# The first norm's squares summed by rows on ScalarE, with x loaded in column halves

### Which function is being tuned?

```python
def rmsnorm(x, g):
    ms = jnp.mean(x * x, axis=-1, keepdims=True)
    return x * lax.rsqrt(ms + EPS) * g

for l in range(DEPTH):                       # DEPTH = 2, x is (1, 512, 1024) float32
    h = rmsnorm(x, norm_mix[l])
    ... = jnp.split(h @ w_in[l], split_points, axis=-1)    # r_i, g_v, r_f, r_q, ...
    ...
```

### What was edited?

Every token tile of x (128 x 1024) is loaded as two halves of 512 columns. The first halves go out first; the second halves of tiles 0 and 2 are issued by SyncE after weight unit 0, those of tiles 1 and 3 by ScalarE. In the first layer the eight column squares, their seven sums on VectorE and the two mean products are gone. ScalarE squares each token tile's raw rows over all 1024 columns, with a running sum per partition, after the copies of k = 1 to 4, and computes the factor of each token from the four sums. VectorE multiplies the identity by each tile's factors (and by 1024), and one product with the matrix of 1/1024 spreads the factors over the partitions, from where ScalarE copies them to NS in two halves. `norm_hi` in the first layer now runs k = 0 to 5 before `values_out("r_i")`, as the second layer did already, and not k = 0 and 1. Semaphore counts of later norms shift.

```diff
 sync:
             sp.dma_start(CO[:, 0:P], consts[:, 0:P]).then_inc(p_x[0], 16)
+            for t in (0, 2):
+                sp.dma_start(Rf(2 * t, 1), x[0, t * P:(t + 1) * P, 0:512]).then_inc(p_x[t], 16)
             sp.wait_ge(p_vec, 1)
             sp.dma_start(Rf(24, 1)[0:KC, 0:P], norm_mix[0].rearrange("(a b) -> a b", b=P)).then_inc(p_x[0], 16)
-            for t in (0, 2):
-                sp.dma_start(R(2 * t, 2).rearrange("p a b -> p (a b)"), x[0, t * P:(t + 1) * P, :]).then_inc(p_x[t], 16)
...
+                    if u == 0:
+                        for t in (0, 2):
+                            sp.dma_start(Rf(2 * t + 1, 1), x[0, t * P:(t + 1) * P, 512:]).then_inc(p_x2, 16)
 tensor:
                 if L == 0:
+                    pe.wait_ge(p_x2, 16 * TT)
                     for k, (s, count) in ((4, (u_hi, 1)), (5, (p_vec, 3)), (6, (u_hi, 3)), (7, (p_vec, 4))):
...
-                            some(block, (1, 0, 1, 3)[k - 4])
+                            some(block, (1, 0, 1, 2)[k - 4])
                     pe.wait_ge(p_dma, 16)
+                    pe.wait_ge(p_vec, 6)
+                    mm(M[0][:, :], mean_w, R(18)[:, 0, :]).then_inc(ms_done, 1)
                 else:
                     some(block, 2)
-                norm_tokens(0, M[2])
-                norm(0)
+                    norm_tokens(0, M[2])
+                    norm(0)
                 rest(block)
                 if L == 0:
+                    pe.wait_ge(*of_layer(rstd_ready, 4))
                     params(0)
 scalar, factors(n):
+                if (n, now[0]) == (0, 0):
+                    act.wait_ge(*of_layer(ms_done, 1))
+                    for half in (slice(0, 256), slice(256, 512)):
+                        do(act.activation(NS[:, half], M[0][:, half], ACT.Copy), rstd_ready)
+                    return
 scalar, prologue:
             for t in (1, 3):
-                act.dma_start(R(2 * t, 2).rearrange("p a b -> p (a b)"), x[0, t * P:(t + 1) * P, :]).then_inc(p_x[t], 16)
+                act.dma_start(Rf(2 * t, 1), x[0, t * P:(t + 1) * P, 0:512]).then_inc(p_x[t], 16)
+            for t in (1, 3):
+                act.dma_start(Rf(2 * t + 1, 1), x[0, t * P:(t + 1) * P, 512:]).then_inc(p_x2, 16)
...
-                if k == 5:
-                    square(0, 0)
-                    act.wait_ge(p_vec, 3)
-                    square(0, 1)
-            for k in range(2, KC):
-                if k % 2:
-                    act.wait_ge(p_vec, 3 + k // 2)
-                square(0, k)
-                if k in (3, 6):
-                    feed(5 + k // 3)
+                if 1 <= k <= TT:
+                    t = k - 1
+                    act.wait_ge(p_x[t], 48 if t == 0 else 16)
+                    act.wait_ge(p_x2, 16 * TT)
+                    do(act.activation(flat(R(16, 2)), flat(R(2 * t, 2)), ACT.Square, accum_out=SM[:, 36 + t:37 + t]))
+                if k == TT:
+                    do(act.activation(SM[:, 32:36], SM[:, 36:40], ACT.Ln, scale=1.0 / D, bias=eps), rstd_ready)
+                    do(act.activation(SM[:, 32:36], SM[:, 32:36], ACT.Exp, scale=-0.5), rstd_ready)
+            feed(7)
...
                 factors(0)
-                first = 6 if L else 2
-                norm_hi(0, first)
+                norm_hi(0, 6)
                 values_out("r_i")
-                norm_hi(first, 6)
                 values_out("g_v")
                 norm_hi(6, 8)
 vector, prologue:
-                if k == 6:
-                    add_squares(0, 1, 2)
-            add_squares(0, 2, 8)
+                if k == 5:
+                    dve.wait_ge(rstd_ready, 2)
+                    for t in range(TT):
+                        ts(R(18)[:, 0, t * P:(t + 1) * P], ident, SM[:, 32 + t:33 + t], float(D), ALU.mult, ALU.mult, s=p_vec if t == TT - 1 else None)
```

More of the change, by code:

```diff
@@ L294, in build @@
         p_x = [whole(f"pro_x_in{t}") for t in range(TT)]
-        PRO_VEC, PRO_ACT, PRO_PE = 9, 7, 15
+        p_x2 = whole("pro_x_rest_in")
+        PRO_VEC, PRO_ACT, PRO_PE = 10, 7, 15
         v_chain, a_chain = sem("vector_steps"), sem("scalar_steps")
@@ L746, in norm @@
             def norm(n):
-                pe.wait_ge(*of_layer(sq_used, 7 * n + 7))
+                pe.wait_ge(*of_layer(sq_used, 7 * n))
                 mm(M[3][:, :], mean_w, NS).then_inc(ms_done, 1)
             def norm_tokens(n, bank):
-                pe.wait_ge(*of_layer(sq_used, 7 * n + 7))
+                pe.wait_ge(*of_layer(sq_used, 7 * n))
                 for t in range(TT):
@@ L888, in mem_columns @@
             def mem_columns():
-                pe.wait_ge(p_vec, 9)
+                pe.wait_ge(p_vec, 10)
                 for n in range(4):
@@ L1294, in _ @@
             turned(7, range(TT - 1)).then_inc(p_pe, 1)
-            pe.wait_ge(*of_layer(sq_used, 7 * 3 + 6))
-            pe.wait_ge(*of_layer(sq_ready, 8 * 3 + 8))
+            pe.wait_ge(*of_layer(sq_used, 7 * 2 + 6))
+            pe.wait_ge(*of_layer(sq_ready, 8 * 2 + 8))
             for t in range(TT):
@@ L1328, in square @@
                 if k >= 3:
-                    act.wait_ge(*of_layer(sq_used, 7 * n + k - 2))
+                    act.wait_ge(*of_layer(sq_used, 7 * (n - 1) + k - 2))
                 do(act.activation(TH[:, k % 2, :] if k else NS, X[:, k, :], ACT.Square), sq_ready)
@@ L1515, in _ @@
                 if L == 0:
-                    act.wait_ge(p_vec, 8)
+                    act.wait_ge(p_vec, 9)
                     lb = PS[:, 20:22, 0:2]
@@ L1823, in add_squares @@
                 for k in range(max(k0, 1), k1):
-                    dve.wait_ge(*of_layer(sq_ready, 8 * n + k + 1))
+                    dve.wait_ge(*of_layer(sq_ready, 8 * (n - 1) + k + 1))
                     tt(NS, NS, TH[:, k % 2, :], ALU.add, sq_used)
@@ L1837, in norm_out @@
             def norm_out(gain):
-                dve.wait_ge(*of_layer(rstd_ready, 2))
+                dve.wait_ge(*of_layer(rstd_ready, 2 if now[0] else 4))
                 for k in range(KC + 1):
```

### Where does the old version spend its time?

How to read it: one execution, slowest core, us unless ns; L and a number is a source line. 1 busy time by engine, 2 the same in 40 slices (tenths; PEclk the granted TensorE clock), 3 DMA queues, 4 the chain that set the end, 5 groups by cost and what they waited for, 6 DMA issues and landing times.

```text
span 1980.2 us, 30741 instructions
## 1 busy us (share of the span) xinstructions
PE 1955.4 (99%) x11867; PEld 1619.8 (82%) x11867; DVE 963.6 (49%) x1433; ACT 915.8 (46%) x1561; POOL 1084.7 (55%) x1356
## 2 busy tenths in 40 slices
PE   7999999999999999999999999999999999999998
PEld 6788788888888888888887877888798888888887
DVE  5887778846143321211258787787631532211212
ACT  6755555345445442423355646353553544333323
POOL 4564554946835454646464555368585445545451
PEclk9999999999999999999999999999999999999999
DMA  5422323333422333333343233233343233333331
GB/s 174 121 76 79 83 80 92 86 105 108 145 86 80 98 96 96 97 99 97 96 99 78 76 86 81 76 91 87 113 138 112 74 93 100 97 96 96 98 99 70
DMA packets 196686, 190.72 MB, mean 96 GB/s; under 512 B 23674, under 2 KB 190140, under 8 KB 196156
## 3 DMA queue, kind: packets, MB, share of 16 engines
q1 hardware_dynamic: 195964, 186.66, 32.2%
q10 hardware_dynamic: 576, 2.10, 0.3%
HBM read 184.51 MB, written 3.15 MB: 95 GB/s over the span
## 4 chain that ended last, share of the span: by engine, by line
PE 92%; DVE 3%; ACT 3%; issue 1%; DMA 0%; SPq 0%; DVEq 0%; ACTq 0%
PE gemm L640 84%; PE mix L640 7%; DVE work L1811 1%; DVE work L1820 1%; ACT w_hi L1318 1%; PE mix L1214 0%; DMA work<-in_x_dram 0%; ACT work_split L1469 0%; PE mix L1110 0%; DVE work L2202 0%; ACT work L1433 0%; ACT work L1434 0%; DMA w_raw<-in_w_in_dram 0%; SPq L503 0%; PE mix L881 0%
## 5 line engine op out<-in xcount | busy, mean ns | idle before, releaser
L633 POOL TENSOR_TENSOR w_lo<-w_raw,w_hi 128x256 fp32r<-128x256 f32 x676 | 563.6, 834 | 867.3 <-ACT w_hi L1318 866.8
L640 PE MATMUL gemm<-work_split,w_hi 128*128 128x512 f32 (+1 forms) x2064 | 604.0, 377 | 2.8 <-ACTq L1409 2.8
L640 PE MATMUL gemm<-h_hi,w_hi 128*128 128x512 f32 x1440 | 568.6, 395 | 1.5 <-DVE h_lo L1820 1.5
L634 POOL TENSOR_TENSOR w_lo<-w_raw,w_hi 128x256 fp32r<-128x256 f32 x676 | 567.1, 839 | 0.0
L640 PE MATMUL gemm<-h_hi,w_lo 128*128 128x512 f32 x1440 | 560.9, 390 | 0.0
L640 PE MATMUL gemm<-h_lo,w_hi 128*128 128x512 f32 x1440 | 560.8, 389 | 0.0
L1318 ACT ACTIVATE w_hi<-w_raw 128x512 fp32r<-128x512 f32 x676 | 384.8, 623 | 236.5 <-DMA w_raw<-in_mlp_w_dram 186.3
L640 PEld LDWEIGHTS gemm<-work_split,w_hi 128*128 128x128 f32 x2064 | 378.5, 188 | 74.0 <-ACTq L1409 3.7
L640 PE MATMUL gemm<-work_split,w_lo 128*128 128x512 f32 (+1 forms) x1032 | 388.0, 376 | 0.0
L640 PEld LDWEIGHTS gemm<-h_hi,w_hi 128*128 128x128 f32 x1440 | 270.3, 188 | 66.2 <-issue 6.6
L640 PEld LDWEIGHTS gemm<-h_hi,w_lo 128*128 128x128 f32 x1440 | 270.3, 188 | 57.1
(11 more groups left out here) (312 smaller groups left out, 1651.8 us busy)
## 6 DMA issues: line engine op xcount, KB each, us to landing
w_raw<-in_mlp_w_dram SPq DMA_DIRECT2D x256, 256.0 KB, 2.6
w_raw<-in_w_in_dram SPq DMA_DIRECT2D x208, 256.0 KB, 2.7
w_raw<-in_xattn_w_kv_dram SPq DMA_DIRECT2D x64, 256.0 KB, 2.9
w_raw<-in_w_branch_dram SPq DMA_DIRECT2D x32, 256.0 KB, 2.6
w_raw<-in_w_out_dram SPq DMA_DIRECT2D x32, 256.0 KB, 2.6
w_raw<-in_xattn_w_q_dram SPq DMA_DIRECT2D x32, 256.0 KB, 2.7
w_raw<-in_xattn_w_o_dram SPq DMA_DIRECT2D x32, 256.0 KB, 2.7
w_raw<-in_w_in_dram SPq DMA_DIRECT2D x32, 128.0 KB, 4.0
```

The lines of the kernel that those rows point to most:

```text
L633: pool.tensor_tensor(lo[:, 0:half], raw[:, 0:half], hi[:, 0:half].bitcast(F32), ALU.subtract)
L634: pool.tensor_tensor(lo[:, half:], raw[:, half:], hi[:, half:].bitcast(F32), ALU.subtract).then_inc(split_ready, 1)
L640: return pe.matmul(o, w, a, start=start, stop=stop, skip_group_check=True)
```

### How fast was the old version?

| what | us |
|---|---|
| timed runs, median of 3 | 1981.47 |
| timed runs, lowest and highest | 1980.79, 1982.21 |
| profiled execution, span of core 0 | 1980.2 |
| PE busy (share of the span) | 1955.4 (99%) |
| ACT busy | 915.8 (46%) |
| DVE busy | 963.6 (49%) |
| POOL busy | 1084.7 (55%) |

### What was expected?

TensorE was taken as the bound. r_f starts 6.0 us later, runs 11.1 us to 59.6 us plus up to 2 us for the clock, against 55.81 us: 3.8 to 5.8 us lost. Forecast 1986.3 us, range 1978.3 to 1990.0 us.

### Did it help?

The kernel needs nearly the same time, 0.27% more.

The changed kernel takes 1987.14 us (median of 11 runs, 1985.79 to 1987.77) against 1981.75 us for the kernel before (11 runs, the three of the table among them): 5.4 us slower, ratio 1.0027 with a 95% interval from 1.0018 to 1.0035. The profiled execution spans 1985.9 us, its mean granted clock is 0.996 (before 0.998).

The account below looks back on a forecast made before the run.

Parts of the forecast that it names:

- The gain of the earlier norm does not reach r_f: Before r_f: the factor is ready near 28 us, some 5 us earlier, but r_f needs r_i's banks and starts 6.0 us later.
- The banks come free at 48.5 us: ScalarE before r_f: r_i's banks, free at 41.1 us before, wait for unit 12's split and come free at 48.5 us.
- r_f then runs without a stall, 11.1 us: r_f on TensorE: 48 matmuls at 0.23 us, ending at 59.6 us, up to 2 us more if the clock falls.
- The first transposes come about 2 us sooner: Start of the kernel on TensorE: smaller first loads start the transposes about 2 us sooner.
- The row squares cost about as much as the column squares: ScalarE's prologue: four double-width row squares take about the same busy time, but earlier, delaying later columns and units 3 and 4.
- The other side: SyncE's rows avoid the 5.26 us stall; r_f starts at about 43.3 us; kernel about 1980.0 us; chance of faster 0.14.

### Why was the prediction right?

The measured time, 1987.14 us, lies 0.8 us from the forecast of 1986.3 us; the kernel became slower, as forecast, and by the mechanism forecast. The main cause: in the first layer ScalarE now splits six columns of h before it empties the PSUM banks of r_i, which r_f needs, and the splits of weight units 10, 11 and 12, which stand between these columns, wait for their transfers; the last two are issued by SyncE only at 40.7 and 42.3 us. TensorE idles 8.25 us before r_f. With only this order put back the changed kernel took 1980.74 us; with only this order put into the kernel before it took 1986.68 us (ratio 1.0023, interval 1.0014 to 1.0033). Against the 1981.96 us that 31 runs of the kernel before gave, the first has no loss left, and the second has lost 4.7 us of the change's 5.4.

- *The gain of the earlier norm does not reach r_f.* Right. The factor came 4.5 us earlier (forecast 5), r_i and g_v ended 2.8 us earlier, and r_f started 5.7 us later.
- *The banks come free at 48.5 us, by the sum of the split of unit 12 at 45.83 us, one column of h and two copies.* Right: the split came at 45.41 us and r_f started at 48.18 us. The step rests on SyncE's order of issues, which the change leaves alone, and unit 11 was issued within 0.2 us of where it was. There was some luck in how near it came: single loads ahead of it took other times than before (the parameter row 4.32 us and not 5.26, the four loads of gla_w_a 4.83 us and not 2.54), and these differences nearly cancelled.
- *r_f then runs without a stall, 11.1 us, with up to 2 us more for the clock.* Slightly under-sized: it took 13.55 us to the transpose behind it, against 11.21 us in the run with the splits of units 10 to 12 moved behind the banks, where its products, all but the first, started 0.23 us apart. So the clock cost 2.3 us. The granted clock was 0.50 between 45 and 50 us, the lower level of 1.2 GHz, after 8.25 us of idle time (0.84 already between 40 and 45 us); the first products started 0.43 us apart and the later ones 0.23 us, at 2.4 GHz. The Trainium skill, on the page "TensorE: Matmul & The Clock Gate", in the section "Wait — 56ns, not 53.3ns?", gives 426.7 and 215.7 ns between starts for 512 columns at the two levels; the trace agrees at the lower one, and its 0.23 us at the upper one is slightly longer.
- *The first transposes come about 2 us sooner.* Mis-sized: 1.16 us, from 8.11 to 6.95 us. They now wait for the small row of the norm's gain, no longer for x. It did not matter to the end, since TensorE then waited for the split of unit 3 until 25.05 us.
- *The row squares cost about as much as the column squares, but delay later units a little.* As seen: four row squares of 1.05 us with a read of 0.18 us each, about 4.9 us, against eight of 0.63 us, about 5.0 us. ScalarE split unit 3 at 22.78 us (before 18.65 us), and TensorE waited 1.06 us for its low part, 2.01 us in the run with the old order put back; before there was no such wait.
- *The other side: the parameter rows issue without their stall, and then about 1980.0 us.* The stall came again (4.32 us), and unit 12 was issued at 42.25 us. When SyncE issued the rows and the small loads behind the next weight units, r_f started at 43.0 us, near the 43.3 us that this case gave. The kernel then took 1982.13 us, about 2 us more than that case said: r_f's first products ran at the lower clock there too, and r_f ended at 55.65 us and not at 54.4 us.

Where the 5.7 us by which r_f starts later come from can be split: with the splits of units 10 to 12 moved behind the banks, order kept, TensorE idled 2.59 us and the kernel took 1981.27 us. With the splits left in place and SyncE's rows moved, so that no transfer was waited for, it idled 3.37 us. So 4.9 to 5.7 of the 8.25 us of idle time are the transfers' and the smaller part the six columns'. The order alone, without the wait for the transfers, costs little: the kernel took 1981.27 us with the splits moved and 1982.13 us with the rows moved, against 1980.74 us with the old order. The intervals of all three overlap, though no run with the rows moved (1981.43 us and more) was as fast as any with the old order (1981.16 us and less).

All six kernels agree on one sum: from r_f's end to the end of the span they take 1924.2 to 1924.6 us. Only r_f's end moved.

What stays open: whether the rest of the change, with the old order, is a gain. Its r_f ended 1.8 us earlier, and seven of its ten runs were faster than any of the 31 of the kernel before, but the ratio is 0.9994 with an interval from 0.9984 to 1.0003. It still waits for single columns of h (1.31 and 0.95 us), whose splits stand behind the same transfers. Open too is which of SyncE's small loads holds back the weight units.

### What carries over to other kernels?

When a change makes one input of a stage ready earlier, list every other thing the stage waits for, above all the release of its PSUM banks, and read for each which queue orders it. An engine that runs its instructions in order passes on the wait of the slowest of them: work put in front of a release takes with it every transfer wait that stands between. Small loads in an issuing queue count by their issue time and not by their bytes: here rows of 4 KB took from 0.29 to 5.26 us to issue.

### What did the runs show of the hardware?

- Issuing small loads can take long. The 4 KB row of norm_mem behind the two loads that broadcast s5_log_step took 5.26 us to issue before and 4.32 us after; with the rows moved it took 0.29 us, and the loads behind it took the time (2.79 us for one that took 0.58 us before). What holds the queue there was not tried. The packets point at the two broadcasts, 2 KB each in elements of 4 bytes: from 31 to 36 us of the changed kernel the DMA engines moved 545 packets of 4 bytes and nothing else (0 GB/s), while unit 10, issued behind the broadcasts at 25.87 us, was still waited for. With the rows moved, units 9 to 12 were issued ahead of these broadcasts, and none was waited for. No run moves the broadcasts alone, so this is not shown.
- The idle time just before does not tell by itself whether the clock falls. With the splits of units 10 to 12 moved behind the banks, r_f's products came after 2.59 us of idle time and started 0.23 us apart at once, in the one execution traced. With SyncE's rows moved they came after 3.37 us, and in the changed kernel after 8.25 us; there they started 0.43 us apart for 3.4 and 5.3 us. In the kernel before the granted clock was 0.79 from 30 to 35 us behind a gap of 1.19 us and eight one-column products; in the changed kernel, without those products and without that gap, it was 1.00 in the same stretch.
